# Instruction orders, PSUM banks and chunking around three stages of a two-block transformer kernel

**Trace summary.** The page is one execution under the profiler, slowest core; times in us unless marked ns, Lnnn a source line. Parts: engine busy times, 40 slices in busy tenths (PEclk is TensorE's granted clock), DMA queues, the critical chain, the costliest instruction groups (busy, mean ns, idle before and its releaser), DMA issues.

```text
span 874.8 us, 13487 instructions
## 1 busy us (share of the span) xinstructions
PE 855.4 (98%) x5664; PEld 738.7 (84%) x5664; DVE 592.0 (68%) x736; ACT 442.4 (51%) x591; POOL 114.4 (13%) x74
## 2 busy tenths in 40 slices
PE   8999999999999999999999999998989999999998
PEld 7786888888788887888988889997868999999996
DVE  5694577756756679887788788775876555555553
ACT  4744465656953656654543445441264644444440
POOL 1000001111000014123144344440000000000000
PEclk9999999999999999999999999999999999999999
DMA  9936645555004437226464566555877465555521
GB/s 334 335 103 240 240 145 192 193 182 177 27 13 155 165 97 249 88 97 217 145 215 151 201 229 208 182 191 137 261 277 240 145 203 188 188 191 193 193 97 48
DMA packets 68117, 155.96 MB, mean 178 GB/s; under 512 B 3113, under 2 KB 6922, under 8 KB 68058
## 3 DMA queue, kind: packets, MB, share of 16 engines
q1 hardware_dynamic: 65024, 146.80, 49.7%
q0 software_dynamic: 2224, 7.67, 2.6%
q10 hardware_dynamic: 810, 0.63, 0.4%
HBM read 146.70 MB, written 7.34 MB: 176 GB/s over the span
## 4 chain that ended last, share of the span: by engine, by line
PE 87%; DVE 8%; ACT 3%; issue 1%; POOL 0%; ACTq 0%; DVEq 0%; POOLq 0%
PE bank L728 18%; PE bank L729 18%; PE bank L730 17%; PE bank L1052 7%; PE bank L1054 7%; PE bank L1050 7%; PE bank L721 2%; PE bank L835 2%; DVE wlo L1714 1%; ACT whi L1325 1%; PE bank L825 1%; PE bank L1113 1%; PE bank L936 1%; PE bank L875 1%; DVE pT L1815 1%
## 5 line engine op out<-in xcount | busy, mean ns | idle before, releaser
L1714 DVE TENSOR_TENSOR wlo<-ring,whi 128x2048 fp32r<-128x2048 f32 (+1 forms) x103 | 253.7, 2468 | 133.0 <-ACT whi L1325 132.7
L1325 ACT ACTIVATE whi<-ring 128x2048 fp32r<-128x2048 f32 (+1 forms) x104 | 198.5, 1910 | 206.6 <-PE bank L730 145.7
L728 PE MATMUL bank<-whi,hT 128*128 128x512 f32 (+1 forms) x512 | 201.6, 394 | 7.7 <-DVE wlo L1714 3.7
L730 PE MATMUL bank<-whi,hT 128*128 128x512 f32 (+1 forms) x512 | 198.8, 388 | 0.0
L729 PE MATMUL bank<-wlo,hT 128*128 128x512 f32 (+1 forms) x512 | 198.8, 388 | 0.0
L1050 PE MATMUL bank<-hT,whi 128*128 128x256 f32 x512 | 145.4, 284 | 0.0
L1052 PE MATMUL bank<-hT,whi 128*128 128x256 f32 x512 | 144.8, 283 | 0.0
L1054 PE MATMUL bank<-hT,wlo 128*128 128x256 f32 x512 | 144.8, 283 | 0.0
L728 PEld LDWEIGHTS bank<-whi,hT 128*128 128x128 f32 x512 | 96.1, 188 | 30.3 <-DVE wlo L1714 4.5
L730 PEld LDWEIGHTS bank<-whi,hT 128*128 128x128 f32 x512 | 96.1, 188 | 19.7
L729 PEld LDWEIGHTS bank<-wlo,hT 128*128 128x128 f32 x512 | 96.2, 188 | 18.6 <-issue 0.2
(11 more groups left out here) (290 smaller groups left out, 1027.2 us busy)
## 6 DMA issues: line engine op xcount, KB each, us to landing
ring<-in_w_ff SPq DMA_DIRECT2D x64, 1024.0 KB, 5.3
ring<-in_ple_gate_w SPq DMA_DIRECT2D x8, 1024.0 KB, 5.0
ring<-in_w_kv SPq DMA_DIRECT2D x8, 1024.0 KB, 5.0
ring<-in_b_w_in SPq DMA_DIRECT2D x8, 1024.0 KB, 5.0
ring<-in_a_w_in SPq DMA_DIRECT2D x7, 1024.0 KB, 14.1
ring<-in_w_in SPq DMA_DIRECT2D x6, 1024.0 KB, 5.4
ring<-in_w_glu SPq DMA_DIRECT2D x6, 1024.0 KB, 10.3
ring<-in_a_w_out SPq DMA_DIRECT2D x4, 1024.0 KB, 5.8
```

Source lines behind the costliest of these rows:

```text
L728: pe.matmul(bank_cols, high[:, at[0], at[1]], w_high, start=first, stop=False)
L730: return pe.matmul(bank_cols, low[:, at[0], at[1]], w_high, start=False, stop=last)
L1325: act.activation(whi[at], raw_rows(g), ACT.Copy).then_inc(high_made, 1)
L1714: dve.tensor_tensor(wlo[at], raw_rows(g), whi[at], ALU.subtract).then_inc(low_made, 1)
```

**Timings so far.**

- timed, median (lowest to highest): 877.9 us (876.27 to 879.3)
- the profiled execution's own time: 876.58 us
- its span in the profile: 874.8 us
- TensorE (PE) busy: 855.4 us, 98%
- VectorE (DVE) busy: 592.0 us, 68%
- ScalarE (ACT) busy: 442.4 us, 51%
- GpSimd (POOL) busy: 114.4 us, 13%
- mean granted TensorE clock: 0.999
- read from and written to HBM: 146.70 MB and 7.34 MB, 176 GB/s over the span

**Task.**

```python
def pool_mixer(h, w_in, w_group, scale, w_out):       # first block, layer 0
    u, z = jnp.split(h @ w_in, 2, axis=-1)
    ...                                               # pooled = windowed means of u, minus u
    mixed = jnp.einsum('bsgc,gcd->bsgd', pooled, w_group).reshape(B, S, D_MODEL) * scale
    return (mixed * jax.nn.silu(z)) @ w_out

x = x + pool_mixer(rms_norm(x, a_norm[i]), ...)
x = x + (p[i] @ ple_w[i]) * jax.nn.sigmoid(x @ ple_gate_w[i])

def s5_mixer(h, ...):                                 # second block, layer 1
    ...                                               # coefficients from lam, b, c; chunked scan over tokens
    g = jax.nn.gelu(y).astype(h.dtype)
    val, gate = jnp.split(g @ w_glu, 2, axis=-1)
    return val * jax.nn.sigmoid(gate)

def sq_relu_mlp(h, w1, w2):                           # second block, after the mixer of each layer
    return jnp.square(jax.nn.relu(h @ w1)) @ w2       # 1024 -> 4096 -> 1024
```

**Patch.** Six edits, with nothing taken out of the arithmetic:

- At the program's head ScalarE takes the squares of `x` ahead of its wait for VectorE's three gains, and splits the next weight half ahead of its wait for the S5 inputs and the reciprocal root.
- The turn of the mixture (`mixed`) and its high parts stand between the two column halves of the first embedding product (`ple0`) instead of behind both.
- The turn of the first S5 coefficient block (`wT` of block 0) uses banks 2 and 3 instead of 4 and 5; the first `taps` use 4 and 5.
- At the end of the first MLP VectorE makes the weight half of `refill(("f2", 0, 6), 0)`, which is the second half of the last `f2` block, ahead of `s5_inject(7)` instead of behind it.
- Behind the scan VectorE makes the low part of a half of the first `val` block before, not after, it copies out `state_out` 2.
- The gelus' first two chunks of 256 columns are split one by one: VectorE makes the high and the low part of chunk 0, ScalarE the high part of chunk 1. The product waits for each of the two.

```diff
@@ -180,8 +180,11 @@
     for g in range(4):
         u.add(("pool", g), "a")
     gemm(u, "mixed", 2, "v")
-    gemm(u, "ple0", 2, "a")
-    turned_in_two(u, "mixed")
+    for nb in range(2):
+        for t in range(NT):
+            u.add(("ple0", nb, t), "a")
+        if nb == 0:
+            turned_in_two(u, "mixed")
     rolled(u, "a_out", "x0", "v")
     rolled(u, "gate0", "kv", "a")
     gemm(u, "k", 2, "a")
@@ -294,7 +297,7 @@
                 u.add((("f1", layer, i), 0, n), "v", bank=hidden_bank(layer, i) + n)
         if layer == 0 and i == LATE_TURN:
             for k in range(2):
-                u.add(("wT", i - 1, k), "a", bank=4 + k)
+                u.add(("wT", i - 1, k), "a", bank=2 + k)
         if layer == 0 and 0 < i <= IN_MLP:
             for half in range(GH):
                 u.add(("taps", i - 1, half), "v", bank=4 + half)
@@ -751,7 +754,9 @@
                             if turned_by and nb == 0 and t == 0 and k % 2 == 0:
                                 emptied(("T", turned_by, k // 2))
                             if gelus and t == 0 and k % 2 == 0:
-                                pe.wait_ge(gelu_ready, k // 2 + 1)
+                                pe.wait_ge(gelu_ready, k // 2 + 2 if k else 1)
+                            if gelus and t == 0 and k == 1:
+                                pe.wait_ge(gelu_ready, 2)
                             last = three(banks[t][:, 0:width], (hT_hi, hT_lo), (k, slice(t * P, t * P + P)),
                                          w_high[:, kk, :], w_low[:, kk, :], k == 0, k == KC - 1)
                         if half:
@@ -850,7 +855,8 @@
             for nb in range(2):
                 for t in range(NT):
                     ple(0, nb, t)
-            turn("mixed", h, ready=lambda k: emptied(("mixed", k // 2, 1)))
+                if nb == 0:
+                    turn("mixed", h, ready=lambda k: emptied(("mixed", k // 2, 1)))
             out_and_gate(0, "a_out", "mixed")
 
 
@@ -1362,13 +1368,14 @@
                     act.activation(whi[:, half, n], ring[:, 0, 2048 * half + 512 * kk:2048 * half + 512 * kk + 512], ACT.Copy)\
                         .then_inc(high_made if kk == 3 else piece_high, 1)
             fill(2)
+            squares_of_x(0)
             act.wait_ge(gains_ready, 3)
-            squares_of_x(0)
-            act.wait_ge(s5_landed, 80)
-            act.activation(lam[:, 22, :], lam[:, 2, :], ACT.Exp).then_inc(dt_ready, 1)
-            root(0)
             for nb in range(2):
                 refill(("u", nb), 0)
+                if nb == 0:
+                    act.wait_ge(s5_landed, 80)
+                    act.activation(lam[:, 22, :], lam[:, 2, :], ACT.Exp).then_inc(dt_ready, 1)
+                    root(0)
                 if nb:
                     act.wait_ge(zr_ready, 1)
                     act.activation(lam[:, 5, :], lam[:, 3, :], ACT.Exp).then_inc(exp_ready, 1)
@@ -1389,7 +1396,8 @@
                 copy_out(("pool", g), pooledT[:, 2 * g:2 * g + 2, :].rearrange("p c s -> p (c s)"))
             for nb in range(2):
                 tokens_out("ple0", nb, pl_tok[0])
-            turned_high("mixed", "a_scale")
+                if nb == 0:
+                    turned_high("mixed", "a_scale")
             refill(("za", 1), 1)
             refill(("a_out", 0), 0)
             refill(("a_out", 0), 1)
@@ -1629,7 +1637,7 @@
                 if n == 1:
                     act.activation(yv[:, :, 0:2], from_bank[:, :, 0:2], ACT.Gelu_apprx_tanh).then_inc(first_gelus, 1)
                     act.wait_ge(first_gelus, 1)
-                    act.activation(hT_hi[:, 0:2, :], ybuf[:, 0:2, :], ACT.Copy).then_inc(gelu_high, 1)
+                    act.activation(hT_hi[:, 1, :], ybuf[:, 1, :], ACT.Copy).then_inc(gelu_high, 1)
                     for to, src in (late, (yv, from_bank)):
                         act.activation(to[:, :, 2:4], src[:, :, 2:4], ACT.Gelu_apprx_tanh).then_inc(act_emptied, 1)
                 else:
@@ -2276,13 +2284,15 @@
                         refill(("f1", layer, i), 1)
                     if layer == 0 and 0 < i <= IN_MLP:
                         s5_taps(i - 1)
-                    if layer == 0 and i < FC:
+                    if layer == 0 and i < FC - 1:
                         s5_inject(i)
                     if layer == 0 and i in (2, 3, 4):
                         waves_made(i - 2)
 
                     if i and (layer or i < FB):
                         refill(("f2", layer, i - 1), 0)
+                    if layer == 0 and i == FC - 1:
+                        s5_inject(i)
                     if i and (layer or i < FB - 1):
                         refill(("f2", layer, i - 1), 1)
                 dve.wait_ge(inv_ready, layer + 1)
@@ -2323,16 +2333,19 @@
             dve.memset(states[:, :, 0:1], 0.0)
             for pair in range(2):
                 spin_pair(pair)
+            refill(("f2", 0, FB - 2), 1)
             b = filled(("state_out", 2))
             dve.tensor_copy(yc[:, 0, :, 64:128].rearrange("p j (g o) -> p j g o", g=4),
                             b[:, :].rearrange("p (g j o) -> p j g o", g=4, j=L)).then_inc(dve_emptied, 1)
-            refill(("f2", 0, FB - 2), 1)
+            dve.wait_ge(first_gelus, 1)
+            link(dve.tensor_copy(hT_hi[:, 0, :], ybuf[:, 0, :]))
+            dve.tensor_tensor(hT_lo[:, 0, :], ybuf[:, 0, :], hT_hi[:, 0, :], ALU.subtract).then_inc(gelu_ready, 1)
             for n in range(4):
                 if n == 2:
                     refill(("f2", 0, FB - 1), 0)
+                c = slice(2 * n if n else 1, 2 * n + 2)
                 dve.wait_ge(gelu_high, n + 1)
-                dve.tensor_tensor(hT_lo[:, 2 * n:2 * n + 2, :], ybuf[:, 2 * n:2 * n + 2, :], hT_hi[:, 2 * n:2 * n + 2, :],
-                                  ALU.subtract).then_inc(gelu_ready, 1)
+                dve.tensor_tensor(hT_lo[:, c, :], ybuf[:, c, :], hT_hi[:, c, :], ALU.subtract).then_inc(gelu_ready, 1)
             refill(("f2", 0, FB - 1), 1)
             for hh in range(2):
                 refills(("val", hh))
```

**Forecast.** The prediction took TensorE, busy for 98% of the span, to bound the kernel, so only its waits could be won. Five terms (2.0, 1.4, 0.5, 0.5, 0.1 us) summed to 4.5 us: 877.9 to 873.4 us, between 871.3 and 876.3 us.

**Outcome.** Faster: a run takes 0.65% less time than it did.

The changed kernel took 871.71 us in the median of four executions (871.07 to 873.36), against 878.01 us for the kernel before (four executions, 876.27 to 879.3). The ratio is 0.9935, with a 95% interval of 0.9921 to 0.9949, which is a gain of 4.5 to 6.9 us. The profiled execution took 871.07 us, its span 869.3 us, 5.5 us less than before.

A forecast was written before the change was run, and what follows sets the result against it.

The forecast's parts named there:

- The MLP's end: End of first MLP: TensorE's 2.1 us wait for the last weight half's low part should go; 2.0 us counted.
- Banks: First taps: other banks end TensorE's single 1.4 us wait for ScalarE to empty theirs; 1.4 us counted.
- Head: Program's head: the 1.52 us wait goes, but the next half arrives by DMA at 29.92 us regardless; 0.5 us counted.
- most of what TensorE wins it will wait there: Head: next half, arriving at 29.92 us, is split until about 34.1 us, so TensorE waits there; 0.5 us remains.
- Mixture's turn: Ahead of the product with the mixture: second embedding half covers a wait of at most 0.7 us; 0.5 us counted.
- Gelus: Gelus' 1.7 us of waits shrink little: chunk 0 comes earlier, later chunks follow ScalarE's chain; 0.1 us counted.
- the forecast's rival: Weights arrive no sooner, waits re-form one block later, moved state copy costs 1 to 2 us: about 877.5 us; 0.19 within 0.3%.

**Why the prediction was right, and where its terms were off.**

The forecast was 873.4 us, 4.5 us faster than the kernel before, with 871.3 us as its lower bound. Measured were 871.71 us, close to that bound, and a gain of 6.3 us by the medians (4.5 to 6.9 us), 5.5 us by the profiled spans. The main cause is as forecast: TensorE bounds the kernel, and four of its stalls were shortened or removed, which gave 5.4 us between the landmarks around them. The largest is the wait of 2.1 us for the last weight half at the first MLP's end. With that order alone put back the kernel took 874.1 us, the wait returned with 2.13 us, and the MLP's end came 2.44 us later.

- *The MLP's end (the last weight half's low part made ahead of the S5 coefficients), forecast 2.0 us:* 2.43 us. The reason given, that VectorE made the coefficients first, was only half of it. With the old order, but with GpSimd's operations beside it cut to a quarter, the wait vanished too (2.39 us won). VectorE's split before the coefficients had been held for 4.68 us where it takes 2.29 us alone. The changed order leaves that block in place and puts the coefficients, which nobody waits for yet, behind the half that TensorE wants.
- *Banks (the taps no longer wait 1.4 us for ScalarE to empty theirs), forecast 1.4 us:* 1.45 us, and 1.46 us with only this and the MLP's order edited.
- *Head (ScalarE's split earlier, but the next half held by its transfer), forecast 0.5 us:* 0.65 us. The step "most of what TensorE wins it will wait there" held: ScalarE could start on the next half only at 29.42 us, its low part was ready at 33.7 us (forecast about 34.1 us), and TensorE waited 0.91 us where it had waited 1.52 us one half earlier.
- *Mixture's turn (moved ahead of the second embedding half, which covers its wait), forecast 0.5 us:* 0.90 us, of the four terms that gave something the one furthest off in proportion. The wait of 0.67 us went entirely; it was discounted for no reason that a row gave, and its restart was left out.
- *Gelus (two chunks split one by one), forecast 0.1 us:* nothing that can be told from zero. Counted from VectorE's last states of the scan, the first product of `val` came 0.5 us earlier and its second half at the same time, 13.22 against 13.23 us. Two effects cancel: with VectorE's copy of the state put back ahead of the weight half, the second half came after 13.03 us. So the chunks give 0.2 us, and the later copy, which the forecast's rival had put at 1 to 2 us, costs 0.2 us.

What was mis-sized is the price of a stall: I took the printed idle, or less, and so all four terms that gave something came out too small, by 1.0 us together. Products of 512 columns start 0.23 us apart here and last 0.39 us each, so the idle time, counted from the end of the one before, leaves out about 0.16 us, and the first product behind a stall keeps the next one back by another 0.1 us. With the MLP's order put back, the 2.13 us wait cost 2.40 us from start to start; at the head, 1.80 us went by the same count (27.28 to 29.53 us, less two steps) and 1.16 us came back (32.51 to 34.12 us), which is the gain there. The taps' wait, ahead of smaller products, cost about what is printed (1.45 for 1.38 us). The Trainium skill, TensorE: Matmul & The Clock Gate, "Step-by-step: what each phase is for", says that the drain of one matmul overlaps the filling of the next; this trace agrees, with 0.23 us from start to start against 0.39 us of duration.

The rival, that weights delivered no sooner would form the waits again, came true at the head, for 0.91 of 1.52 us, and nowhere else. Without the edits of the head, the two of the MLP gave as much (1.46 and 2.43 us) as with them (1.45 and 2.43 us).

What stays open is the rest, between 5.5 us by the spans and 6.3 us by the medians. It is within the interval. A part may be the clock: in the one profiled execution with only the head and the mixture changed, TensorE fell to 1.2 GHz behind the 2.1 us wait and lost 1.60 us more, while three other profiles with the same wait (the kernel before, the one with the order put back, and the one with only the edits behind the scan) stay at 2.4 GHz. If that happens in some executions, removing the wait saves more than its length on average. That is argued, not shown: one profile caught it. The mean granted clocks of the timed executions point the same way: 0.995 to 1.000, 0.9984 on average, in 31 executions with the wait (the kernel before, the one with only the head and the mixture changed, the one with the order put back), against 0.998 to 1.000, 0.9995 on average, in eight without it (the changed kernel and the one with the two MLP edits alone). But three executions of the kernel before at a clock of 1.000 took 877.34 to 878.24 us, above its fastest of 876.19 us, so the clock isn't all of the spread.

**What to carry to other kernels.**

When one engine is busy for 98% of the span, list its waits, price each from start to start of its instructions rather than by the printed idle, and ask of each whether the next input is there. Here the gains of the stages, measured apart, added up to what they gave together within 0.1 us; only at the head did the next transfer take back 1.16 of 1.80 us. When a two-input VectorE operation lasts twice its usual time, look at GpSimd in the same stretch before reordering VectorE; VectorE's order and less work on GpSimd were each a remedy for the same 2.4 us here. An edit that makes the first piece of a chain earlier is worth little if the chain's later pieces set the next wait: 0.5 us at the gelus' first product left 0.2 us at the second half.

**What the runs showed of the hardware that was not expected.**

- VectorE's split of 128x2048 in fp32 took 2.29 us alone and 4.68 us when GpSimd's operation of 3.00 us was under way as it began; it ended 2.15 us after GpSimd's.
- Behind one idle stretch of 2.13 us, TensorE's granted clock fell from 2.4 to 1.2 GHz for some 3 us in one execution (1.60 us lost), and stayed at 2.4 GHz behind the same stretch in three others.
